# An expert's first unit of 32 slots, computed as four column tiles

### Which function is being tuned?

```python
logits = xf @ w_router
top_val, top_idx = lax.top_k(logits, 2)
gates = softmax(top_val)
# for each expert e and the tokens xb that chose it:
y_e = (silu(xb @ w1[e]) * (xb @ w3[e])) @ w2[e]
# the two results of a token are summed, weighted by its gates
```

### What does the change do?

The last unit's worth of an expert's count decides: where the count, less the full units of 64, is at most 32, the expert is marked small. Its first unit then holds 32 tokens (slots 0 to 31), and the later units are full. The plan's code carries the mark. For such a first unit TensorE takes another branch: the up product runs as four column tiles of 32, one for each quarter of the chunk (128 columns of w1 and of w3), and the down product as four tiles, for two halves of the output and two pairs of inner tiles; their two partial sums are added in the last product of the sub-layer, through `unit_of`. The up weights are laid out by quarters on the host. Every first unit, small or not, now stands behind a branch.

```diff
+        def code_of(eng, b):
+            return eng.value_load(plan_int[0:1, 0, bass.ds(b, 1)], min_val=1, max_val=256 * UNITS * F_CHUNKS)
...
-            code = eng.value_load(plan_int[0:1, 0, bass.ds(b, 1)], min_val=1, max_val=64 * UNITS * F_CHUNKS)
-            n_a, n_b, base = code & 7, (code >> 3) & 7, code >> 6
+            code = code_of(eng, b)
+            n_a, n_b, base = code & 7, (code >> 4) & 7, code >> 8
             return n_a, n_b, base, base + n_a
...
+        def by_tile(v):
+            return v.rearrange("p (q n) -> p q n", q=2)
+        def up_part(side, s, which):
+            return bank[UP_BANK[side][s]].rearrange("p (q c n) -> p q c n", q=2, c=2)[:, :, which, :]
...
-                        eng.activation(act_e[:, s, :], bank[UP_BANK[side][s]][:, 0:256], ACT.Silu).then_inc(e_silu, 1)
+                        eng.activation(by_tile(act_e[:, s, :]), up_part(side, s, 0), ACT.Silu).then_inc(e_silu, 1)
...
-                eng.memset(subs, 1.0)
                 eng.memset(ends[:, 0:1], 0.0)
-                eng.tensor_copy(unit_of, unit_no)
...
-                for sub in range(1, SUBS):
-                    link(eng.tensor_scalar(over, cnt, float(SUB * sub), None, ALU.is_gt))
-                    link(eng.tensor_tensor(subs, subs, over, ALU.add))
+                b_edge = [P, E_N, 8]
+                link(eng.tensor_tensor(over.rearrange("p a b c -> p a (b c)"), cnt.unsqueeze(2).to_broadcast(b_edge),
+                                       edge.unsqueeze(1).to_broadcast(b_edge), ALU.is_gt))
+                link(eng.tensor_reduce(counted, over, AX.X, ALU.add))
+                link(eng.tensor_scalar(subs, counted[:, :, 0], 1.0, None, ALU.add))
+                link(eng.tensor_tensor(small, subs, counted[:, :, 1], ALU.subtract))
...
+                link(eng.scalar_tensor_tensor(moved, bank[5][:, 0:16].rearrange("p (a b) -> p a b", a=TT), float(SUB // 2),
+                                              small.unsqueeze(1).to_broadcast(b3), ALU.is_ge, ALU.mult))
+                link(eng.scalar_tensor_tensor(place, moved, float(SUB // 2), place, ALU.mult, ALU.add))
...
+                link(eng.scalar_tensor_tensor(coded, small, 8.0, subs, ALU.mult, ALU.add))
+                two = coded.rearrange("p (a b) -> p b a", b=2)
                 at = starts.rearrange("p (a b) -> p b a", b=2)
                 by_pair = plan.rearrange("p a (c j) -> p a c j", c=F_CHUNKS)
                 b4 = [P, F_CHUNKS, E_N // 2]
-                link(eng.scalar_tensor_tensor(quad[:, 0, :], two[:, 1, :], 8.0, two[:, 0, :], ALU.mult, ALU.add))
-                link(eng.scalar_tensor_tensor(quad[:, 0, :], at[:, 0, :], 64.0, quad[:, 0, :], ALU.mult, ALU.add))
+                link(eng.scalar_tensor_tensor(quad[:, 0, :], two[:, 1, :], 16.0, two[:, 0, :], ALU.mult, ALU.add))
+                link(eng.scalar_tensor_tensor(quad[:, 0, :], at[:, 0, :], 256.0, quad[:, 0, :], ALU.mult, ALU.add))
...
+                b_head = [P, UNITS, E_N]
+                link(eng.tensor_tensor(headed, index.unsqueeze(2).to_broadcast(b_head), starts.unsqueeze(1).to_broadcast(b_head),
+                                       ALU.is_equal))
+                link(eng.tensor_tensor(headed, headed, small.unsqueeze(1).to_broadcast(b_head), ALU.mult))
+                link(eng.tensor_reduce(is_head, headed, AX.X, ALU.add))
+                link(eng.scalar_tensor_tensor(unit_of, is_head, half_no, unit_no, ALU.mult, ALU.add))
...
-                        eng.tensor_tensor(act_e[:, s, :], act_e[:, s, :], bank[UP_BANK[side][s]][:, 256:512], ALU.mult)\
+                        eng.tensor_tensor(by_tile(act_e[:, s, :]), by_tile(act_e[:, s, :]), up_part(side, s, 1), ALU.mult)\
...
-                    n_a, n_b, base_a, base_b = pair_of(eng, b)
+                    code = code_of(eng, b)
+                    n_a, small_a, n_b, small_b, base_a = code & 7, code & 8, (code >> 4) & 7, code & 128, code >> 8
+                    base_b = base_a + n_a
                     def landed(m):
                         eng.wait_ge(item_in[m], b * 16 + 16 * (USES[m] + 1))
                     def up(side, s, h, freed):
                         m = 2 * side + h
-                        if s == 0:
-                            landed(m)
-                        w = ring[:, m, :].rearrange("p (k c n) -> p k c n", k=4, c=2)
+                        w = ring[:, m, :].rearrange("p (k q n) -> p k q n", k=4, q=4)
                         out = bank[UP_BANK[side][s]]
                         for k in range(4):
-                            for which in range(2):
+                            for q in range(2):
                                 for j in range(2):
-                                    ins = eng.matmul(out[64 * j:64 * j + 64, 256 * which:256 * which + 256],
-                                                     hg_now[:, side, s, 4 * h + k, :], w[:, k, which, 256 * j:256 * j + 256],
-                                                     start=h == 0 and k == 0 and which == 0, stop=h == 1 and k == 3,
+                                    ins = eng.matmul(out[64 * j:64 * j + 64, 256 * q:256 * q + 256],
+                                                     hg_now[:, side, s, 4 * h + k, :], w[:, k, 2 * j + q, :],
+                                                     start=h == 0 and k == 0 and q == 0, stop=h == 1 and k == 3,
                                                      tile_position=(0, 64 * j), skip_group_check=True)
-                                    if s == 0 and k == 0 and which == 0 and j == 0:
+                                    if s == 0 and k == 0 and q == 0 and j == 0:
                                         ins.then_inc(slot_used[freed], 1)
                         if h == 1:
                             ins.then_inc(e_up, 1)
+                    def up_small(side, h, freed):
+                        m = 2 * side + h
+                        w = ring[:, m, :].rearrange("p (k q n) -> p k q n", k=4, q=4)
+                        for k in range(4):
+                            for q in range(4):
+                                ins = eng.matmul(bank[UP_BANK[side][0]][32 * q:32 * q + 32, 0:256],
+                                                 hg_now[:, side, 0, 4 * h + k, 0:32], w[:, k, q, :],
+                                                 start=h == 0 and k == 0, stop=h == 1 and k == 3,
+                                                 tile_position=(0, 32 * q), skip_group_check=True)
+                                if k == 0 and q == 0:
+                                    ins.then_inc(slot_used[freed], 1)
+                        if h == 1:
+                            ins.then_inc(e_up, 1)
+                    def head_up(side, h, freed, small):
+                        landed(2 * side + h)
+                        with eng.If(small > 0):
+                            up_small(side, h, freed)
+                        with eng.Else():
+                            up(side, 0, h, freed)
                     def up_a(s, h):
                         if h == 0:
                             eng.wait_ge(hg_ready, base_a + (s + 1))
                             if s == 0:
                                 eng.wait_ge(e_act, base_a + 1)
-                        up(0, s, h, 0 if h else 5)
+                        if s == 0:
+                            head_up(0, h, 0 if h else 5, small_a)
+                        else:
+                            up(0, s, h, None)
                     def up_b(s, h):
                         if h == 0:
@@ -1833,7 +1889,10 @@
                                 eng.wait_ge(e_act, base_a + ((n_a & 4) + 1))
                             else:
                                 eng.wait_ge(e_act, base_b + 1)
-                        up(1, s, h, 2 if h else 1)
+                        if s == 0:
+                            head_up(1, h, 2 if h else 1, small_b)
+                        else:
+                            up(1, s, h, None)
                         if s == 0 and h == 0:
                             eng.wait_ge(e_added, base_a + 1)
                             all_subs(eng, n_a, lambda r: turn(0, base_a, r))
@@ -1856,26 +1915,50 @@
                                     ins.then_inc(slot_used[freed[j]], 1)
                         return ins
+                    def down_small(side, ts, freed=()):
+                        w = ring[:, 4 + side, :].rearrange("p (k n) -> p k n", k=4)
+                        for t in ts:
+                            for j in range(2):
+                                at = 64 * j + 32 * (t // 2)
+                                ins = eng.matmul(bank[DOWN_BANK[side][0]][at:at + 32, :], act_t[side][0][:, 32 * t:32 * t + 32],
+                                                 w[:, t, 512 * j:512 * j + 512], start=t % 2 == 0, stop=t % 2 == 1,
+                                                 tile_position=(0, at))
+                                if t == 0 and j < len(freed):
```

(67 more changed lines are left out.)

### What did one profiled run look like?

One profiled execution on the slowest core, in us unless ns is written; L12 is line 12 of the kernel. 1 busy time (PEld: TensorE's weight loads), 2 busy tenths in 40 slices (PEclk: granted clock), 3 DMA queues, 4 the chain that ended last, 5 costly groups with the idle time before them and its releaser, 6 DMA issues.

```text
span 1506.9 us, 29174 instructions
## 1 busy us (share of the span) xinstructions
PE 1401.5 (93%) x11756; PEld 944.6 (63%) x11757; DVE 414.0 (27%) x784; ACT 303.5 (20%) x522; POOL 87.7 (6%) x117
## 2 busy tenths in 40 slices
PE   5989989999999987979999999999999999899996
PEld 4776779999986776535545554554555554555455
DVE  4986246555324323240110101101011011010102
ACT  5452144333121214100110111101010011011101
POOL 0141000000000002000000000000000000000000
PEclk9999999999999988989999999999999999999998
DMA  9445883443566034999899999999999999999940
GB/s 399 182 169 229 371 324 124 193 159 113 190 273 267 1 158 179 346 402 421 329 390 429 402 392 429 414 377 428 430 374 411 428 405 392 428 398 390 428 177 29
DMA packets 33118, 466.40 MB, mean 310 GB/s; under 512 B 3680, under 2 KB 3808, under 8 KB 4256
## 3 DMA queue, kind: packets, MB, share of 16 engines
q1 hardware_dynamic: 32832, 464.56, 75.2%
q0 software_dynamic: 224, 0.93, 0.2%
HBM read 464.43 MB, written 1.05 MB: 309 GB/s over the span
## 4 chain that ended last, share of the span: by engine, by line
PE 81%; DMA 9%; DVE 5%; ACT 2%; issue 2%; DVEq 0%; POOLq 0%; SPq 0%; POOL 0%; PEldq 0%; ACTq 0%
PE psum L1813 31%; PE psum L1851 15%; PE psum L1553 8%; DMA ring<-in_moe 8%; PE psum L1570 4%; PE psum L1521 3%; PE psum L1322 2%; PE psum L1844 2%; PE psum L1629 2%; PE psum L1603 1%; PE psum L1433 1%; PE psum L1894 1%; PE psum L1785 1%; PE psum L1446 1%; PE psum L1716 1%
## 5 line engine op out<-in xcount | busy, mean ns | idle before, releaser
L1813 PE MATMUL psum<-ring 128*64 128x256 f32 x4928 | 551.7, 383 | 24.6 <-DMA ring<-in_moe 21.3
L1813 PEld LDWEIGHTS psum<-ring 128*64 128x64 f32 x4928 | 355.5, 138 | 221.4 <-issue 26.2
L1257 DVE TENSOR_TENSOR arena<-arena,psum 128x256 f32<-128x256 f32 x77 | 32.5, 422 | 546.4 <-ACT arena L790 543.8
L790 ACT ACTIVATE arena<-psum 128x256 f32<-128x256 f32 x77 | 29.5, 384 | 575.3 <-PE psum L1813 575.3
L1263 DVE TENSOR_TENSOR arena<-arena,psum 128x512 f32 x77 | 53.0, 688 | 233.0 <-PE psum L1851 233.0
L1851 PE MATMUL psum<-ring,arena 128*64 128x512 f32 x448 | 107.1, 599 | 0.0
L1553 PE MATMUL psum<-sq_r,arena_r 128*128 128x256 f32 x352 | 100.2, 285 | 7.0 <-DVE h_r L1075 5.5
L1851 PE MATMUL psum<-ring,spread 128*64 128x512 f32 x448 | 101.4, 594 | 0.1
L1553 PE MATMUL psum<-h_r,arena_r 128*128 128x256 f32 x352 | 99.8, 283 | 0.0
L1553 PE MATMUL psum<-sq_r,ring_r 128*128 128x256 f32 x352 | 99.4, 282 | 0.0
L483 POOL COPY ring<-arena 128x512 f32 x77 | 46.2, 616 | 795.4 <-PE psum L1813 770.2
(11 more groups left out here) (303 smaller groups left out, 1334.6 us busy)
## 6 DMA issues: line engine op xcount, KB each, us to landing
ring<-in_moe SPq DMA_DIRECT2D x168, 2048.0 KB, 12.9
ring<-in_pre SPq DMA_DIRECT2D x48, 2048.0 KB, 12.0
ring<-in_pre SPq DMA_DIRECT2D x5, 1024.0 KB, 5.3
ring<-in_pre SPq DMA_DIRECT2D x1, 1536.0 KB, 12.2
arena<-in_pa SPq DMA_DIRECT2D x1, 1154.0 KB, 5.5
x<-in_x SPq DMA_DIRECT2D x1, 1024.0 KB, 7.5
out<-h SPq DMA_DIRECT2D x1, 1024.0 KB, 3.9
ring<-in_pre SPq DMA_DIRECT2D x1, 768.0 KB, 9.4
```

The source lines that it names most:

```text
L1257: eng.tensor_tensor(act_e[:, s, :], act_e[:, s, :], bank[UP_BANK[side][s]][:, 256:512], ALU.mult)\
L1813: ins = eng.matmul(out[64 * j:64 * j + 64, 256 * which:256 * which + 256], hg_now[:, side, s, 4 * h + k, :], w[:, k, which, 256 * j:256 * ...
```

### How long did it take before?

| what | value |
|---|---|
| median time of 3 runs | 1505.55 us |
| the profiled execution's own time | 1508.62 us |
| span of its trace | 1506.9 us |
| PE busy | 1401.5 us (93%) |
| VectorE, ScalarE, GpSimd busy | 414.0, 303.5, 87.7 us |
| first and last up matmul of the expert loop | 597.4 and 1455.9 us |
| granted TensorE clock, mean | 0.974 |

### What did the forecast say?

The prediction took TensorE and transfers to bound the expert loop in turn, with transfers limiting the gain: 5 us a chunk over six periods is 30 us, plus 2 from the last pair, giving 1474 us, range 1462 to 1497 us.

### Did it help?

The edit cost 25.6% of the run time.

The changed kernel takes 1887.76 us (median of 4 runs, 1879.83 to 1903.66) against 1505.38 us of the kernel before: ratio 1.2555, 95% interval 1.2465 to 1.2645. It was forecast 2% faster and is 26% slower. The profiled execution took 1882.0 us, its span is 1880.2 us.

The account below looks back on a forecast made before the run.

Parts of the forecast that it names:

- Transfers bound the gain: Expert loop: a chunk takes 123.6 us and its transfers 117 us, so only about 6 us a chunk can go.
- 118.5 foretold: Expert loop after the change: a chunk becomes bound by transfers, near 118.5 us, 5 us less over six periods.
- A small unit saves about 5 us of TensorE: Up and down products of a small unit: four tiles side by side halve 7.2 us and 3.8 us.
- Two to four small units a chunk, three in the sum: Expert loop, 11 units a chunk: two to four estimated small; three taken, saving 15 us of TensorE.
- Seven branches a pair at 0.2 to 0.3 us each: TensorE's expert loop: the added branches cost 6 to 8 us a chunk.
- The gaps of 0.3 us: Gaps in the chain of waits, from which the cost of a branch on TensorE was estimated at 0.2 to 0.3 us.
- a net of 7 to 9 us a chunk: TensorE's part of a chunk: what leaves it after branch costs, more than the 6 us that transfers allow.
- about 1 us on VectorE: Ahead of the expert loop: added VectorE work of about 1 us.
- The rival for a slower outcome: Expert loop: with one small expert or none, branches cost more than they save; near 1530 us; chance of slower 0.09.

### Why was the prediction wrong?

The main cause is the size of the code in TensorE's expert loop, and the prediction had no term for it. The change grew the loop from 336 to 416 matmuls. In a whole chunk (four pairs of experts) the kernel before fetches no code; the changed one fetches about eight packets of 16.4 KB for each of the 28 pairs, and TensorE waits. Code that never runs shows it alone: added to the kernel before until its loop had 420 matmuls, it took that kernel from 1506.02 to 1955.33 us, with 293 instruction packets for 49. Added to only 378 matmuls, it left the time at 1508.83 us and the packets at 49. Taking code that never runs out of the changed kernel, down to 332 matmuls, brought it from 1887.76 to 1479.05 us, again with 49.

The Trainium skill bears on this in "Runtime: NRT & Kernel Launch", section "Instruction fetch mechanics": instruction memory is refilled in blocks of 16 KiB, 256 instructions, TensorE's holds 128 KiB, and a taken branch to code outside a window of two pages waits for a fetch. The traces agree on the block (4.57 MB in 279 packets), and the changed kernel's stops fit the last point; but the kernel before, whose loop is longer than two blocks by the count below, takes its branches without a packet. The same section says that no instruction cache profits from locality and that a long kernel need not fit. This case differs: the kernel before passes a chunk of four rounds with no instruction packet, outgrowing what is held cost 409 us, and the measurement decides. An estimate with the page's figures: in the traces an up or down product stands as four records (two weight loads, two multiplications) and a transpose as two. If each record is an instruction, the changed loop, without waits, registers and branches, has 400 x 4 + 16 x 2 = 1632 of them, 6.4 blocks of the eight that 128 KiB would give, and yet that loop isn't kept. The one of 378 matmuls, 5.8 blocks, is, and so is that of the kernel before, 5.1. The 8.2 packets a pair are more than 6.4 blocks, so by this estimate every round fetches the whole loop.

Point by point:

- Transfers bound the gain: a chunk took 123.6 us, its transfers alone 117, so at most about 6 us a chunk could go. This is right for this kernel once its code fits. A chunk then took 118.75 us at a DMA share of 1.00, against 118.5 foretold.
- A small unit saves about 5 us of TensorE: right. A half up product of a full unit takes 3.60 us and of a small one 1.86, a down product 3.6 and 1.9, so 5.2 us a unit.
- Two to four small units a chunk, three in the sum: there are two.
- Seven branches a pair at 0.2 to 0.3 us each, 6 to 8 us a chunk: far too much. With both sides of each branch doing the same work, and the code for a fourth unit left out, the kernel took 1508.24 us against 1506.02 of the kernel before. The gaps of 0.3 us that the prediction took for branches are the two transposes, which the trace of the kernel before shows as pieces of their own in a short stretch (L1844 is their line there): `1068.99 0.37 PE psum L1844 x2`.
- The last two errors pull against each other: a net of 7 to 9 us a chunk was forecast for TensorE, and two units at 5.2 us with branches near nothing make some 10. Both exceed what the transfers allow, so the 118.5 us did not depend on them. It came out by its bound; the terms for units and branches were wrong, and that they did no harm was luck.
- What the change adds was put at the seven branches a pair and about 1 us on VectorE, and nothing else: this is the step that failed. It counted what each pair executes and put the 80 matmuls of code that the loop also gained at nothing, without a reason. They cost 409 us: the kernel took 1887.76 us with them beside the body for a fourth unit, and 1479.05 us once that body was gone.
- The rival for a slower outcome, few small units with branches that cost more than they save, near 1530 us, wasn't what happened: there were small units, they saved what they should, and branches cost next to nothing.

Where the time went: per chunk, the changed kernel took 179.28 us where the same work with its code held takes 118.75. TensorE stood still for 43.4 of the 60.5 us between them, named "issue" in the chain, and 17.1 us were work at a lower granted clock (0.86 for 0.99 on average, between the levels of 1.2 and 2.4 GHz): behind a stop, 32 records took 6.41 us at a clock of 0.56, and a little later 3.60 us at 1.00. Over nearly seven chunks this makes the 409 us. The loss isn't one of transfers: the weights' queue was busy for 97.4% of a chunk in the kernel before and for 73.6% in the changed one, and an item landed 9.2 us after its issue for 12.9. It waited for TensorE to free the slots.

What stays open: what makes the edge so sharp, where between 378 and 416 matmuls it lies, whether the size of the whole loop decides or the distance of its jumps, which grows with it, and whether fetches are slow because they share the DMA engines with the weights. None of it was tried. The two kernels with 378 and 420 matmuls ran once each: the first lies within the 5 us by which the kernel before varies, the second 449 us outside.

### What carries over to other kernels?

Before adding a variant to a loop with run-time branches, count the loop's whole code, the bodies that never run too, and look at the instruction queue in the page. In this case a loop that is held added no packets there, and one that isn't added 8 to 9 in every round. Here 378 float32 matmuls in TensorE's loop cost nothing, and 416 cost 409 us. The page of the kernel before (49 packets) tells that its loop is held, but not how much room is left; code that never runs, added before the variant is written, measures that. With a body that no expert of this input reached cut out, the variant gave 1.8%. Where four units can occur, such a body can't simply be cut, and the room has to come from elsewhere, for example from two bodies that become one, which was not tried.

### What did the hardware show that was not expected?

The cost of code has a cliff: 1508.83 us at 378 matmuls, 1955.33 us at 420, with 49 and 293 instruction packets. A branch whose targets are both held is nearly free: 28 rounds with seven more of them cost 2.2 us in all (a ratio of 1.0014 to the kernel before, 1.0002 to 1.0025), and a stretch in which TensorE never rests took 98.00 us with them and 98.01 without. The loss comes with the size and not with the branches: 449 us in the kernel with no new branch, 409 in the one with seven a pair.
